# Layer 1's norm and slot 20's adds: a change of order in a hand-scheduled two-layer decoder kernel

## The chip, the cores and the metric

The kernel runs on one core of one Trainium2 chip. The metric is the device time of one execution in microseconds (us), the median of several runs. The engines of the core are TensorE (PE, the matmuls), VectorE (DVE), ScalarE (ACT), GpSimd (POOL) and SyncE (SP, which issues the loads here). They run at the same time and wait for one another by semaphores, each in the order of its own program.

## The reference

The input is x of 256 tokens by 1024 channels, f32. Two layers are added to it in turn.

```python
# layer 0
h = rms_norm(x, norm0_g)
a, bv, bg, z = split(h @ w_in0)             # 1024 | 1024 | 1024 | 2048 columns
ya = grouped(multiscale_pool(a), pool_w) * pool_scale
u  = causal_depthwise_conv(bv * sigmoid(bg), conv_w, 31 taps) + conv_b
yb = silu(layer_norm(u, cn_g, cn_b))        # norm over the 1024 channels
x  = x + (concat(ya, yb) * silu(z)) @ w_out0
# layer 1
h = rms_norm(x, norm1_g)                    # x * rsqrt(mean(x * x) + eps) * g
q, k, v, z = split(h @ w_in1)               # 1024 columns each
q, k = per-head rms_norm; o = causal attention with ALiBi, 16 heads of 64
x = x + (o * silu(z)) @ w_out1
```

## The kernel before

The activations lie channel by token: a tile is 128 channels by 256 tokens, and eight tiles make the 1024 channels. The weights come as 49 *units* of 1 MB (128 x 2048 f32), numbered in the order in which PE uses them. SP loads unit n into one of four raw buffers (L399), as soon as the unit four before it has been cut. Most units are *cut* into a rounded high part and the low rest, so that three fast products (high x high, high x low, low x high; L1077 to L1079) stand for one f32 product. ACT writes the high part (`cut_hi`, L461) and DVE the low one (`cut_lo`, L740), each in two halves. Five units are *native*: they stay f32 and are multiplied as such (L1111, L1137, L1185), and a native product of 256 columns is two instructions on PE, two *passes*. For four units the low part is made by a DMA that adds (`ADDED`: units 10, 21, 22 and 24): ACT writes the negated high part (L464), and POOL issues one adding DMA for each half (L426).

The units of interest are the four of `ZA` (17 to 20, layer 0's gate), `OA` (21 to 24) and `OB` (25 to 28), layer 0's output product, and `Z1` (29 to 32), layer 1's gate. From 33 on come pairs of q, k and v units with the attention between their steps. A unit of `Z1` has eight steps k of two products, six matmuls.

**The convolution.** Its 31 taps over eight tiles are spread over *slots*; slot n is the work that DVE and ACT do while PE is at unit n. A planner (`conv_plan`, L193) deals them out with assumed costs (`slot_work`). A *single* is one tap of one tile, multiplied and added on DVE (L856). A *product* is one tap of two tiles, multiplied on ACT (two instructions, L548) and added on DVE in one (an *add*, L860). From product 17 on, products have a ring of four buffers, so that product p waits for the add of product p - 4. A *fold* of the planner adds a side sum made by DMA (L853). Every engine goes through the planner's list of a slot in the order in which it stands.

**The end of layer 0.** After slot 21 DVE folds the eight tiles for the channel mean (`fold_mean`, L873, three instructions), and PE multiplies the result with a matrix of ones (`channel_mean`, L1200) behind the sixth product of unit 23 (`MEAN_AT`). DVE subtracts the mean (`centre`, L880, four instructions); ACT, which first casts unit 26 (`cut_hi(OB[1])`), squares the four pairs of tiles (L469); DVE folds the squares (`fold`, L767); and PE sums them over the partitions (`square_sums`, L1154) behind the third product of unit 24 (`SUM2_AT`). The root (L473), its reciprocal (L773) and the norm follow.

**Layer 1's norm.** Behind each pair of tiles of layer 0's output DVE adds the residual (L961), multiplies by the gain into H (L746), ACT squares the pair and writes H's high part, and DVE the low part (`low_h(1, m)`, L753). Units 29 and 30 (`EARLY[1]`) use this H, not yet divided by the root mean square, from `ya_hi` and `ya_lo`; DVE multiplies their results by the inverse root later (`scale_late`, L793), and ACT applies Silu in place (`late_gate`, L492). Units 31 and 32 use the divided H (`over_rms`, and `high_h(2, m)` on ACT). The sum of squares is made in three parts: DVE folds the squares of tiles 0 to 5 into tiles 0 and 1 (`fold(2, 3)`), and PE sums tiles 0 and 1 behind step 1 and tiles 6 and 7 behind step 2 of unit 29.

Of the kernel before, what the change touches and what calls it, by code (L numbers as in the profile page):

```python
# [20 lines left out]
ACT = mybir.ActivationFunctionType  # L21
# [18 lines left out]
BG = [2 * i for i in range(4)]  # L40
BV = [2 * i + 1 for i in range(4)]
A = [8 + g for g in range(4)]
ZB = [12 + i for i in range(4)]
PW = 16
ZA = [17 + i for i in range(4)]
# [3 lines left out]
KU = [33, 39]  # L49
# [74 lines left out]

STEPS = 48
CUT_HI_AT, CUT_LO_AT = (1, 7, 9, 15), (2, 8, 11, 15)
LAST_HI_AT, LAST_LO_AT = (1, 6, 7, 13), (2, 7, 8, 14)
# [43 lines left out]
def slot_work(n):  # L173

    dve, act = 0, 0.8 * len(side_items(n))
    if n + 2 not in NATIVE and n + 2 not in ADDED and n < OA[0]:
        dve, act = dve + 2.3, act + 1.9
    if n + 3 in ADDED[:-1]:
        act += 2.0 if n + 3 == OA[0] else 4.0
    if n - 1 in BV:  # L180
        dve, act = dve + 0.6, act + 1.0
    if n - 1 in A:
        dve += 0.75 * (n - A[0]) + 1.0
    if n - 1 in ZA:
        dve, act = dve + 0.8, act + 0.6
    if n in BG or n in A or n in ZB or n in ZA:
        act += 0.6
    if n in (ZB[0], PW):
        act += 0.7 if n == ZB[0] else 1.6
    return dve, act  # L190


def conv_plan():  # L193

    plan, last, used, count, before, late, folded = {}, {}, [], 0, None, None, []
    left = {pair: [k for k in range(1, TAPS) if k not in side_taps(pair)] for pair in range(4)}
    folds = [2 * pair + (SIDE_ITEMS + i) % 2 for pair in range(SIDE) for i in range(2)]
    dve_time = act_time = 0.0
    for n in range(BG[1], OA[0] + 1):
        plan[n] = []  # L200
        dve, act = slot_work(n)
        length = 6.9 if n in NATIVE else 5.75
        dve_time = min(dve_time, 2.0) + (DVE_SHARE if n < A[3] else DVE_LATE) * length - dve
        act_time = min(act_time, ACT_CARRY) + ACT_SHARE * length - act
        while dve_time > 0 or n == OA[0]:
            here = [pair for pair in left if left[pair] and CONV_PAIRS[pair][0] // 2 < n // 2]
            if not here:
                break
            pair = max(here, key=lambda p: (len(left[p]) - (2 if p == before else 0) - (0 if here == [p] or p < n // 2 - 1 else NEW_LAST), -p))
            before, k, tiles = pair, left[pair].pop(0), CONV_PAIRS[pair]  # L210
            if n == LATE_SLOT and late is None:
                late = len(used)
            free = pair < (n - 1) // 2
            last_ones = n == OA[0] and sum(map(len, left.values())) <= LAST_PRODUCTS
            if last_ones or act_time > 0.8 and free and n < OA[0] and n + 3 != SPARE:
                count += 1
                plan[n].append((tiles, k, len(used), max(last.get(c, 0) for c in tiles), count))
                used.append(count)
                dve_time, act_time = dve_time - 0.61, act_time - 0.8
                last.update({c: count for c in tiles})  # L220
            else:
                for c in tiles:
                    count += 1
                    plan[n].append(((c,), k, None, last.get(c, 0), count))
                    last[c] = count
                dve_time -= 0.8
        while folds and n >= BG[folds[0] // 2 + 1] + SIDE_ITEMS + len(folds) % 2:
            tiles = CONV_PAIRS[folds[0] // 2]
            count += 1
            plan[n].append((tiles, None, folds.pop(0), max(last[c] for c in tiles), count))  # L230
            folded.append(count)
            dve_time -= 0.61
            last.update({c: count for c in tiles})
    return plan, last, used, late, folded
# [4 lines left out]


MEAN_AT = 2, 0, 5
SUM2_AT = 3, 0, 2
EARLY = (BG[0],), (Z1[0], Z1[1])


def hybrid_trunk(nc, xT, w, vec, const, out):
    with ExitStack() as ctx:
# [204 lines left out]
        def _(act):  # L452
            def cut_hi(n, parts=(0, 1)):

                if n >= NU or n in NATIVE:
                    return
                act.wait_ge(raw_in[n % RAW], 16 * (n // RAW + 1))
                if slot_free(n):
                    act.wait_ge(unit_done, slot_free(n))
                for half in parts:  # L460
                    nc.scalar.copy(halves(w_hi, cut_slot(n), half), halves(raw, n % RAW, half)).then_inc(hi_cut, 1)  # L461
                    if n in ADDED:
                        act.wait_ge(hi_cut, 2 * cut_index(n) + half + 1)
                        nc.scalar.mul(halves(w_lo, cut_slot(n), half), halves(w_hi, cut_slot(n), half).bitcast(F32),  # L464
                                      -1.0).then_inc(minus_hi, 1)
# [5 lines left out]
            def take_root(source, n):  # L471
                act.wait_ge(rms_sum, n)
                nc.scalar.activation(root[:, :], source[:, 0:S], ACT.Sqrt, bias=eps[:, 0:1]).then_inc(root_ready, 1)  # L473
# [151 lines left out]
                high_h(1, m)  # L625
            cut_hi(Z1[1])
            take_root(bank[0], 3)
            cut_hi(Z1[2])
            for m in range(4):
                high_h(2, m)  # L630
            cut_hi(Z1[3])

            def head_exp(h):

# [30 lines left out]
                            heads_hi(4 * octet + i)  # L665

            for i, n in enumerate(Z1):
                if i > 1:
                    cut_hi(n + 2)
                to = SZ1[:, 2 * i:2 * i + 2, :]  # L670
                if n in EARLY[1]:
                    late_gate(1, i, to, ACT.Silu, sz1_ready)
                else:
                    act.wait_ge(unit_done, n + 1)
                    nc.scalar.activation(to, bank[n % 4][:, :].rearrange("p (c t) -> p c t", c=2),
                                         ACT.Silu).then_inc(sz1_ready, 1)
# [55 lines left out]
        def _(dve):  # L732
            def cut_lo(n, parts=(0, 1)):

                if n >= NU or n in NATIVE or n in ADDED:
                    return
                s = cut_index(n)
                for half in parts:
                    dve.wait_ge(hi_cut, 2 * s + half + 1)
                    nc.vector.tensor_tensor(halves(w_lo, cut_slot(n), half), halves(raw, n % RAW, half),  # L740
                                            halves(w_hi, cut_slot(n), half).bitcast(F32), ALU.subtract).then_inc(lo_cut, 1)

            def gained(layer, m):

                for c in (2 * m, 2 * m + 1):
                    last = nc.vector.tensor_scalar((H0, H)[layer][:, c, :], X[:, c, :], column((G0, G1)[layer] + c), None, ALU.mult)  # L746
                last.then_inc(h_ready, 1)
# [7 lines left out]

            folds = 0

            def fold(group, pairs):

                nonlocal folds  # L760
                steps = ((0, 2, 2), (0, 4, 2), (0, 6, 2), (0, 1, 1)) if pairs == 4 else ((0, 2, 2), (0, 4, 2))
                for i, (a, b, n) in enumerate(steps):
                    if i < 3:
                        dve.wait_ge(sq_ready, 4 * group + i + 2)
                    if i:
                        dve.wait_ge(folded, folds)
                    nc.vector.tensor_tensor(SQ[:, a:a + n, :], SQ[:, a:a + n, :], SQ[:, b:b + n, :],  # L767
                                            ALU.add).then_inc(folded, 1)
                    folds += 1
# [144 lines left out]
                    low_ya(i)  # L914

            centre()
            fold(1, 4)
            cut_lo(OB[1], (0,))
            take_inverse(2)
            dve.wait_ge(sq_ready, 8)  # L920
# [44 lines left out]
            for m in range(5):  # L965
                if m < 4:
                    residual(m, 0)
                    dve.wait_ge(x_updated, m + 1)
                    gained(1, m)
                if m:  # L970
                    low_h(1, m - 1)
                if m == 2:
                    fold(2, 3)
            cut_lo(Z1[1])
            take_inverse(3)
            cut_lo(Z1[2])
# [48 lines left out]
                        if s == values[i] + 3:  # L1025
                            heads_lo(4 * octet + i)

            for i, n in enumerate(Z1):
                if i > 1:
                    cut_lo(n + 2)  # L1030
                if n in EARLY[1]:
                    scale_late(1, i, SZ1[:, 2 * i:2 * i + 2, :])

            def qk_sums(r):

# [37 lines left out]
        def _(pe):  # L1073
# [178 lines left out]
            for n in Z1:  # L1252
                if n % 4 == 0:
                    pe.wait_ge(root_ready, 3)
                for k in range(KD):
                    channel_step(n, k, {Z1[0]: 1, Z1[2]: 2}.get(n))
                    if n == Z1[0] and k == 1:
                        square_sums(6, (0, 1), bank[0], False)
                    if n == Z1[0] and k == 2:
                        square_sums(0, (6, 7), bank[0], True)  # L1260

            def turn_qk(octet, isq, half):

# [181 lines left out]
```

## Time and profile before

| | |
|---|---|
| median of 3 runs | 329.43 us (329.25 to 330.02) |
| the profiled execution | 329.37 us |
| its span, from first to last instruction | 327.4 us |
| granted TensorE clock, share of full | 0.999 |
| busy: PE | 321.8 us, 98% of the span |
| busy: DVE | 261.1 us, 80% |
| busy: ACT | 235.8 us, 72% |
| busy: POOL | 51.2 us, 16% |

The busy time of an engine is the time in which at least one of its instructions ran. Matmuls are pipelined: a row's own length is longer than the distance to the next one, and the distance is what counts for the time. A row of the timeline may stand for several instructions on end; it then gives the start of the first, the length of all and their number.

### The profile page before, as it was taken

The page shows a single profiled execution, that of the slowest core. Times are in us where ns is not written, and L with a number is a line of the kernel's source. Part 1 is how long each engine was busy: PE and PEld are TensorE (multiplying, and loading weights), DVE is VectorE, ACT ScalarE, POOL GpSimd, SP SyncE. Part 2 cuts the span into 40 slices and gives each one's busy share as a digit, 9 for nine tenths or more (in the row PEclk, how much of TensorE's full clock was granted, in tenths as well). Part 3 has the DMA queues.
Part 4 walks back from the last instruction along what each step waited for, and adds up shares of the span by engine and source line. Part 5 has one row for each costly group of instructions (what it writes and reads, how often), then busy time and mean ns, then how long its engine had stood idle before and what let it go on. Part 6 is the DMA issues. An engine that isn't in the chain of part 4 may idle for free.

```text
span 327.4 us, 5849 instructions
## 1 busy us (share of the span) xinstructions
PE 321.8 (98%) x2244; PEld 295.5 (90%) x2244; DVE 261.1 (80%) x482; ACT 235.8 (72%) x436; POOL 51.2 (16%) x58
## 2 busy tenths in 40 slices
PE   8999999999999999998999999999999999999995
PEld 8899999999999999997999999988887777778885
DVE  2799989999999999999895898846556887758533
ACT  4687999997999889987766557814756667566630
POOL 0050024423224112120000000005500231400000
PEclk9999999999999999999999999999999999999999
DMA  7988478969999699984539244780635323200003
GB/s 275 413 278 355 156 265 224 203 148 344 346 328 214 122 411 292 217 270 93 249 143 397 104 148 152 279 322 13 243 130 166 132 103 129 114 2 0 2 0 130
DMA packets 12843, 64.79 MB, mean 198 GB/s; under 512 B 1424, under 2 KB 1552, under 8 KB 6544
## 3 DMA queue, kind: packets, MB, share of 16 engines
q1 hardware_dynamic: 8064, 53.78, 43.3%
q0 software_dynamic: 4608, 10.49, 17.7%
q8 instruction: 18, 0.29, 0.4%
q10 hardware_dynamic: 144, 0.15, 0.2%
q14 instruction: 9, 0.07, 0.1%
HBM read 52.88 MB, written 1.05 MB: 165 GB/s over the span
## 4 chain that ended last, share of the span: by engine, by line
PE 90%; ACT 4%; DVE 3%; issue 1%; POOL 0%; DVEq 0%; ACTq 0%; POOLq 0%
PE bank L1077 24%; PE bank L1078 23%; PE bank L1079 23%; PE bank L1111 4%; PE bank L1137 3%; PE bank L1185 2%; PE bank L1291 2%; PE bank L1318 2%; PE bank L1154 2%; PE bank L1145 2%; PE bank L1304 2%; ACT scratch L548 1%; DVE scratch L856 1%; ACT w_hi L461 1%; PE bank L1270 1%
## 5 line engine op out<-in xcount | busy, mean ns | idle before, releaser
L740 DVE TENSOR_TENSOR w_lo<-raw,w_hi 128x1024 fp32r<-128x1024 f32 x80 | 95.3, 1222 | 16.9 <-ACT w_hi L461 16.7
L461 ACT CAST w_hi<-raw 128x1024 fp32r<-128x1024 f32 x88 | 88.6, 1047 | 7.5 <-DMA raw<-w 3.8
L1077 PE MATMUL bank<-h_hi,w_hi 128*128 128x256 f32 x320 | 91.1, 285 | 0.0
L1079 PE MATMUL bank<-h_hi,w_lo 128*128 128x256 f32 x320 | 90.5, 283 | 0.0
L1078 PE MATMUL bank<-h_lo,w_hi 128*128 128x256 f32 x320 | 90.5, 283 | 0.0
L1078 PEld LDWEIGHTS bank<-h_lo,w_hi 128*128 128x128 f32 x320 | 61.4, 192 | 0.1
L1077 PEld LDWEIGHTS bank<-h_hi,w_hi 128*128 128x128 f32 x320 | 61.4, 192 | 0.1
L1079 PEld LDWEIGHTS bank<-h_hi,w_lo 128*128 128x128 f32 x320 | 61.4, 192 | 0.0
L856 DVE SCALAR_TENSOR_TENSOR scratch<-scratch,params 128x256 f32<-128x256 f32 x106 | 43.4, 482 | 0.2
L1077 PE MATMUL bank<-ya_hi,w_hi 128*128 128x256 f32 x144 | 42.6, 296 | 0.0
L1078 PE MATMUL bank<-ya_lo,w_hi 128*128 128x256 f32 x144 | 40.7, 282 | 0.0
L1079 PE MATMUL bank<-ya_hi,w_lo 128*128 128x256 f32 x144 | 40.7, 282 | 0.0
L1077 PE MATMUL bank<-w_hi,h_hi 128*128 128x512 f32 x96 | 39.2, 408 | 0.0
L1078 PE MATMUL bank<-w_lo,h_hi 128*128 128x512 f32 x96 | 37.6, 391 | 0.0
L1079 PE MATMUL bank<-w_hi,h_lo 128*128 128x512 f32 x96 | 37.5, 391 | 0.0
L548 ACT ACTIVATE scratch<-scratch,params 128x256 f32<-128x256 f32 x78 | 32.8, 504 | 0.0
L435 POOL DMA_DIRECT2D side_v<-side_ring x24 | 21.0, 905 | 73.9 <-ACT side_ring L528 52.8
L1077 PEld LDWEIGHTS bank<-ya_hi,w_hi 128*128 128x128 f32 x144 | 27.5, 191 | 2.0 <-issue 1.7
L1078 PEld LDWEIGHTS bank<-ya_lo,w_hi 128*128 128x128 f32 x144 | 27.5, 191 | 0.1
L1079 PEld LDWEIGHTS bank<-ya_hi,w_lo 128*128 128x128 f32 x144 | 27.5, 191 | 0.0
L860 DVE TENSOR_TENSOR scratch<-scratch 128x512 f32<-128x512 f32 x39 | 26.1, 690 | 1.0
L446 POOL TENSOR_SCALAR scratch<-scratch 128x8 f32<-128x8 f32 x8 | 5.1, 632 | 116.5 <-DVE scratch L1037 116.2
(106 smaller groups left out, 522.2 us busy)
## 6 DMA issues: line engine op xcount, KB each, us to landing
raw<-w SPq DMA_DIRECT2D x49, 1024.0 KB, 6.9
side_v<-side_ring POOLq DMA_DIRECT2D x24, 256.0 KB, 6.5
w_lo<-raw POOLq DMA_DIRECT2D x8, 512.0 KB, 7.3
X<-xT SPq DMA_DIRECT2D x2, 512.0 KB, 5.2
out<-X SPq DMA_DIRECT2D x4, 256.0 KB, 2.6
consts<-const SPq DMA_DIRECT2D x1, 290.0 KB, 13.3
params<-vec ACTq DMA_DIRECT2D x1, 149.0 KB, 4.9
```

Source lines behind the costliest of these rows:

```text
L435: pool.dma_start(side_v[:, pair, item % 2, :, :], side_home(pair, item), accum_op=ALU.add).then_inc(side_added[pair][item % 2], 16)
L461: nc.scalar.copy(halves(w_hi, cut_slot(n), half), halves(raw, n % RAW, half)).then_inc(hi_cut, 1)
L548: last = nc.scalar.mul(product_home(product)[:, i, :], U[:, c, k:k + S], column(CW + TAPS * c + k))
L740: nc.vector.tensor_tensor(halves(w_lo, cut_slot(n), half), halves(raw, n % RAW, half), halves(w_hi, cut_slot(n), half).bitcast(F32), ALU.s ...
L856: nc.vector.scalar_tensor_tensor(V[:, c, :], U[:, c, k:k + S], column(CW + TAPS * c + k), V[:, c, :], ALU.mult, ALU.add).then_inc(tap, 1)
L860: nc.vector.tensor_tensor(V[:, c:c + 2, :], V[:, c:c + 2, :], product_home(product), ALU.add).then_inc(tap, 1)
L1077: nc.tensor.matmul(dst, wh, ah, start=start, stop=False, skip_group_check=True)
L1078: nc.tensor.matmul(dst, wh, al, start=False, stop=False, skip_group_check=True)
L1079: return nc.tensor.matmul(dst, wl, ah, start=False, stop=stop, skip_group_check=True)
L1111: last = nc.tensor.matmul(dst, wr, (H if n else H0)[:, k, :], start=start, stop=stop, skip_group_check=True)
L1137: return nc.tensor.matmul(dst, wr, SZ[:, (KD if n in OB else 0) + tile, :], start=start and m % 2 == 0, stop=stop, skip_group_check=True)
L1145: nc.tensor.matmul(bank[7][:, 0:P], ones[:, :], ones[:, :], start=True, stop=True, skip_group_check=True)
```

## The change

Four things are changed, and the planner's costs with them.

- **Layer 1's sum.** DVE folds all eight squared tiles into one, in four steps that are now called in two parts (after pair 2 and after pair 3, the latter ahead of the last low part of H), and PE makes one product of it behind step 5 of unit 29.
- **Unit 31 is scaled late.** `EARLY[1]` takes in unit 31. It uses the undivided H, its result is scaled by DVE and gated by ACT like those of units 29 and 30, and the divided H is first used by unit 32.
- **Casts around the divided input.** ACT casts unit 32 ahead of the divided H's high parts in place of behind them, and units 33 and 34 right behind these, ahead of the gates; DVE cuts 33 and 34 between the second and the third late scaling. The Silu table is called for right behind the root.
- **The convolution's plan.** In slot 20 four taps have to stand in the plan before the first product may, so singles lead the adds, and the planner reckons 1.2 us less DVE work of other kinds for slot 20 and 0.8 us less of ACT for slot 16.

```diff
+SQUARE_FOLDS = (0, 2, 2, 2), (0, 4, 2, 3), (0, 6, 2, 4), (0, 1, 1, 4)
...
+    if n == ZA[3]:
+        dve -= 1.2
     if n in (ZB[0], PW):
-        act += 0.7 if n == ZB[0] else 1.6
+        act += 0.7 if n == ZB[0] else 0.8
...
-            if last_ones or act_time > 0.8 and free and n < OA[0] and n + 3 != SPARE:
+            if last_ones or act_time > 0.8 and free and n < OA[0] and n + 3 != SPARE and (n < ZA[3] or len(plan[n]) >= 4):
...
+SUM3_AT = 5
-EARLY = (BG[0],), (Z1[0], Z1[1])
+EARLY = (BG[0],), (Z1[0], Z1[1], Z1[2])
...  on ACT
             take_root(bank[0], 3)
+            prime(ACT.Silu)
             cut_hi(Z1[2])
+            cut_hi(Z1[3])
             for m in range(4):
                 high_h(2, m)
-            cut_hi(Z1[3])
+            cut_hi(KU[0])
+            cut_hi(KU[0] + 1)
...
             for i, n in enumerate(Z1):
-                if i > 1:
-                    cut_hi(n + 2)
...  on DVE
-            def fold(group, pairs):
+            def fold(group, first, last):
                 nonlocal folds
-                steps = ((0, 2, 2), (0, 4, 2), (0, 6, 2), (0, 1, 1)) if pairs == 4 else ((0, 2, 2), (0, 4, 2))
-                for i, (a, b, n) in enumerate(steps):
-                    if i < 3:
-                        dve.wait_ge(sq_ready, 4 * group + i + 2)
-                    if i:
+                for a, b, n, squares in SQUARE_FOLDS[first:last]:
+                    dve.wait_ge(sq_ready, 4 * group + squares)
+                    if first or (a, b) != SQUARE_FOLDS[first][:2]:
                         dve.wait_ge(folded, folds)
...
             centre()
-            fold(1, 4)
+            fold(1, 0, 4)
...
+                if m == 4:
+                    fold(2, 2, 4)
                 if m:
                     low_h(1, m - 1)
                 if m == 2:
-                    fold(2, 3)
+                    fold(2, 0, 2)
...
-            for i, n in enumerate(Z1):
-                if i > 1:
-                    cut_lo(n + 2)
-                if n in EARLY[1]:
-                    scale_late(1, i, SZ1[:, 2 * i:2 * i + 2, :])
+            for i, n in enumerate(EARLY[1]):
+                if i == 2:
+                    cut_lo(KU[0])
+                    cut_lo(KU[0] + 1)
+                scale_late(1, i, SZ1[:, 2 * i:2 * i + 2, :])
...  on PE
-                    channel_step(n, k, {Z1[0]: 1, Z1[2]: 2}.get(n))
-                    if n == Z1[0] and k == 1:
-                        square_sums(6, (0, 1), bank[0], False)
-                    if n == Z1[0] and k == 2:
-                        square_sums(0, (6, 7), bank[0], True)
+                    channel_step(n, k, {Z1[0]: 1, Z1[3]: 2}.get(n))
+                    if n == Z1[0] and k == SUM3_AT:
+                        square_sums(8, (0,), bank[0], True)
```

## Rows read from the trace of the kernel before

**Rows 1.** The page, its first part: busy us, share of the span, instructions.

```profile
PE 321.8 (98%) x2244; PEld 295.5 (90%) x2244; DVE 261.1 (80%) x482; ACT 235.8 (72%) x436; POOL 51.2 (16%) x58
```

**Rows 2.** Busy time of each engine by stage, with granted clock and DMA share.

```profile
core 0: us, PE busy (x) PEld busy (x) DVE busy (x) ACT busy (x) POOL busy (x), PEclk, DMA share, GB/s
122.80:149.20 26.40, 25.56 (x204) 24.92 (x203) 25.41 (x51) 23.56 (x39) 5.15 (x6) 1.00 1.00 259
149.20:291.00 141.80, 141.79 (x868) 122.64 (x869) 103.01 (x181) 90.88 (x161) 18.35 (x16) 1.00 0.45 165
```

**Rows 3.** The chain that ended last, from 120 to 150: start, us, what.

```profile
122.82 1.06 ACT w_hi L461
```

**Rows 4.** Timeline of PE around the channel mean: start, us, instruction, count, idle before.

```profile
147.33 1.03 PE L1137 MATMUL bank<-scratch,raw 128*128 128x256 f32 x4
149.21 0.67 PE L1200 MATMUL bank<-scratch,ones 128*128 128x256 f32 x2 [0.84 <-DVE scratch L873]
```

**Rows 5.** The chain that ended last: layer 1's sum, and one wide matmul.

```profile
186.09 0.86 PE bank L1154 x4
...
209.39 0.23 PE bank L1077
```

**Rows 6.** Timeline of PE at the start of unit 29.

```profile
184.49 0.28 PE L1077 MATMUL bank<-ya_hi,w_hi 128*128 128x256 f32 x1
184.60 0.28 PE L1078 MATMUL bank<-ya_lo,w_hi 128*128 128x256 f32 x1
```

**Rows 7.** Timeline of DVE from 181.5 to 210.5.

```profile
186.31 1.47 DVE L753 TENSOR_TENSOR ya_lo<-H,ya_hi 128x512 fp32r<-128x512 f32 x2
188.03 2.36 DVE L740 TENSOR_TENSOR w_lo<-raw,w_hi 128x1024 fp32r<-128x1024 f32 x2 [0.25 <-ACT w_hi L461]
...
198.15 1.47 DVE L753 TENSOR_TENSOR h_lo<-H,h_hi 128x512 fp32r<-128x512 f32 x2
```

**Rows 8.** Timeline of DVE from 145.9 to 156.5.

```profile
146.65 2.41 DVE L873 TENSOR_TENSOR scratch<-scratch 128x1024 f32<-128x1024 f32 x3 [0.23 <-DVE scratch L860]
...
149.91 2.48 DVE L880 TENSOR_TENSOR scratch<-scratch,bank 128x512 f32<-128x512 f32 x4 [0.25 <-PE bank L1200]
152.31 2.74 DVE L767 TENSOR_TENSOR scratch<-scratch 128x512 f32<-128x512 f32 x4
```

**Rows 9.** Timeline of DVE in slots 19 to 21.

```profile
127.27 4.05 DVE L856 SCALAR_TENSOR_TENSOR scratch<-scratch,params 128x256 f32<-128x256 f32 x10
...
133.96 4.69 DVE L860 TENSOR_TENSOR scratch<-scratch 128x512 f32<-128x512 f32 x6
...
143.92 2.50 DVE L860 TENSOR_TENSOR scratch<-scratch 128x512 f32<-128x512 f32 x4
```

**Rows 10.** Timeline of ACT in slot 20.

```profile
132.96 4.90 ACT L548 ACTIVATE scratch<-scratch,params 128x256 f32<-128x256 f32 x12
```

**Rows 11.** Timeline of PE at the sum of squares in unit 24.

```profile
155.10 0.70 PE L1154 MATMUL bank<-scratch,ones 128*128 128x256 f32 x2
```

**Rows 12.** Timeline of ACT from 148 to 156.5.

```profile
148.74 1.99 ACT L461 CAST w_hi<-raw 128x1024 fp32r<-128x1024 f32 x2 [2.63 <-issue]
150.64 2.42 ACT L469 ACTIVATE scratch<-scratch 128x512 f32<-128x512 f32 x4
153.08 1.28 ACT L480 ACT_TABLE_LOAD   x1
154.37 0.20 ACT L480 ACTIVATE primed<-eps 128x1 f32<-128x1 f32 x1
```

**Rows 13.** DMA: issues at 135, 141, 154.1 (us to landing); queue shares 138.7-140.7, 144.3-146.3.

```profile
raw<-w SPq DMA_DIRECT2D x1, 1024.0 KB, 8.2
...
raw<-w SPq DMA_DIRECT2D x1, 1024.0 KB, 7.3
...
raw<-w SPq DMA_DIRECT2D x1, 1024.0 KB, 4.9
...
q1 hardware_dynamic: 96, 0.79, 95.5%
...
q1 hardware_dynamic: 52, 0.43, 52.6%
```

## The prediction

> **What bounds the kernel now.** I read the page's busy times first: TensorE (PE) is busy 321.8 of 327.4 us [rows 1], so only less work on PE, or less idle time between PE's instructions, can shorten the span. The table by stage says where idle time is: from 122.8 to 149.2 PE is busy 25.56 of 26.40 us, and from there to 291 without a break [rows 2]. So there is one stall, 0.84 us, and the part around layer 1's input has none. The chain of waits leaves PE at 122.82 for ScalarE (ACT) [rows 3] and later goes on over VectorE (DVE). PE's own rows tell where it comes back: products from 147.33, then the channel mean L1200 at 149.21 with 0.84 us idle before it, ended by the last fold L873 [rows 4]. Four f32 passes there take 1.03 us, the last of them 0.38, so one follows the other after 0.216; the last started at 147.98 and the next could have started at 148.20. It started at 149.21: 1.0 us lost. The profiled execution took 329.37 us, 2.0 us more than its span; the median is 329.43, 0.06 above it. I make the sum against 329.37 and add the 0.06.
>
> **Layer 1's sum.** In unit 29 two groups of four f32 passes (L1154) take 0.86 us of the chain each; the row is that of the first [rows 5]. The change adds the last two square tiles and then the two halves on DVE, and leaves one product, two passes: 2 x 0.216 = 0.43. PE saves 1.72 - 0.43 = 1.29 us. PE has no idle time from there to 291 us [rows 2], so all of it reaches the end if nothing new is late. Three things could be, each reckoned in times of before:
>
> - Unit 29 starts at 184.49; a step of six matmuls 0.12 apart takes 0.72 us [rows 6]. The third low pair ends near 187.0 (186.31 + 0.69) [rows 7]; step 4, which wants it, now starts at 187.36, not 1.7 us later: 0.2 us to spare if a signal takes 0.15, as from the fold's end at 149.06 to 149.21 [rows 4, 8]. The folds come next on DVE, 186.91 to 187.60 and 187.70 to 188.12 (0.69 as every add of two tiles, 0.42 as the one-tile fold that ends the mean's, which is 2.41 less 1.23, 0.69 and two hand-overs [rows 8]); the sum behind step 5 wants them at 188.80: 0.5 to spare. The fourth low pair ends at 188.73, wanted by step 6 at 189.23: 0.35.
> - The root comes later, at 189.4 (the second pass at 189.02, and 0.42 as from L1200's second pass to the centring at 149.91 [rows 4, 8]), but the divided input is now wanted by unit 32, at 184.49 + 3 x 5.74 + 0.43 = 202.14, where unit 31 wanted it at 184.49 + 2 x 5.74 + 1.72 = 197.69 (a unit is eight steps). DVE's series is: low halves of unit 30, reciprocal, unit 31, division, before from 188.03 to 199.62 (198.15 + 1.47), now the same pieces from 188.64 to 200.2 [rows 7]; two halves of unit 32 (1.14 apart, two taking 2.36 with a last one of 1.22), two scalings (0.60), two halves of unit 33 and the first of 34: 200.14 + 2.28 + 1.20 + 2.28 + 1.22 = 207.12. Unit 33 starts at 184.49 + 4 x 5.74 + 0.43 = 207.90 and waits for that half: 0.6 us to spare with the signal.
> - Unit 31's gate: one more DVE scaling (0.68) takes the place of an ACT read of the bank. It is queued behind unit 34's casts, so ACT, at the head of its queue, waits for it from about 204.6 to 209.0; the casts of units 35 and 36 queue behind it. They start at about 210.1. Four casts of about 1 us and the last low half behind them end near 215.3. They are wanted when unit 35 starts, 48 matmuls of 0.23 [rows 5] after unit 33, at 218.9: over 3 us to spare, so nothing. ACT's Silu table load, 1.28 us like the others [rows 12], only moves ahead of unit 31's cast, which has over 2 us to spare.
>
> So the term is -1.29; if one margin of 0.2 to 0.6 is missed, some 0.3 of it is lost.
>
> **Slot 20.** Before, slot 20's six adds start with ACT's products: 4.69 us for six, 0.80 apart, ACT's pace of two multiplications (12 in 4.90) [rows 9, 10]. The four of slot 21, ready in time, take 2.50, 0.60 apart [rows 9]. Worked out from the planner, the change swaps two single taps for an add in slot 16 (0.19 us less DVE work, which vanishes in the wait for unit 19's cast), puts two more singles in slot 19 (+0.79, single taps being 0.397 apart by ten in 4.05), and gives slot 20 four singles ahead of six adds, and slot 21 ten items in place of fourteen. Slot 20's first add starts near 136.0 in place of 133.96; the fifth product needs the buffer of the first add, so ACT waits from 136.2 to 136.8: everything ACT does to the end of slot 21 is 0.6 us later. DVE's adds then run 0.60 apart without a gap, slot 21 begins 0.25 us late and has four singles (1.59) less: the fold of the mean starts 1.3 us earlier, at 145.34, and ends at 147.75. With 0.15 for the signal that is 0.3 us ahead of PE's 148.20. The stall at the mean goes.
>
> **Where that stall goes.** Next PE wants the sum of squares, L1154 at 155.10 [rows 11]; the last square fold ended at 152.31 + 2.74 = 155.05 [rows 8]. So that wait was already tight, and a PE 1.0 us earlier waits there unless the folds come 1.0 earlier. Before them: centring (149.91 for 2.48, so 1.0 earlier now) and ACT's four squares, which start at 150.64 because ACT is casting unit 26 from 148.74, after 2.63 us idle [rows 8, 12]. That idle time ends with unit 26's load, issued between 141 and 142 and landed after 7.3 us [rows 13]. The change doesn't bring it forward. With the squares where they were, the second ends 1.2 us behind 150.64, at 151.87, and the first fold starts at 151.98 in place of 152.31: the chain gains 0.33 us and no more.
>
> Worse, the load shares the DMA engines with the add of unit 24's first half, which POOL issues when ACT has written it, so now 0.6 us later. Alone the load's queue moved 0.79 MB in 2 us, beside the add 0.43 [rows 13]; 0.6 us more of sharing costs it 0.6 x (1 - 0.43 / 0.79) = 0.27 us. So this term is -0.33 + 0.27; I take -0.1. Its bounds: a load issued at 154.2, without an add beside it, took 4.9 us, one that ran beside several took 8.2 [rows 13]. With 4.9 the centring is the limit and the gain is the full 1.0; with 8.2 the load is 0.9 later and the chain loses 0.6. In the rows the load's queue has 52.6% of the engines' time beside the add. The Trainium skill ("DMA: Bandwidth & Descriptors", Queues, rings and completion order) says that an engine takes one packet in turn from each queue row that has work; by that rule the load would get about half for as long as the add lasts, which the trace bears out.
>
> Sum: 329.37 - 1.29 - 0.1 = 327.98, with 0.06 for the median 328.0 us.
>
> **Rivals.** *The whole stall is saved.* The load of unit 26 lands as much earlier as the centring: for it, the add now starts later and may leave the load alone at first; against it, the add is still issued before the load or beside it, so that the two run side by side to the load's end. 329.43 - 1.29 - 1.01 = 327.1. Chance 0.15.
>
> *The load lands late*, up to the 8.2 us of unit 25's: 329.43 - 1.29 + 0.57 = 328.7. For it the 0.6 us above, and that so long a load has been seen; against it that only one add is in flight here, where unit 25's load had several beside it. Chance 0.13.
>
> *ACT is held up by the moved table switch.* If a switch cost as much again as its row, 1.28 us more, unit 31's high half and the whole DVE series behind it would be 1.28 later, 0.65 past the margin before unit 33: 328.0 + 0.65 = 328.65. Against it: the load at 153.08 took 1.28 and the next activation started at 154.37, with nothing between [rows 12]. Chance 0.07. The Trainium skill ("ScalarE: Activation LUTs", What ACT_TABLE_LOAD costs) gives 1283 ns for the load and about 1380 ns for a drain, 2.66 in all; by that the result would be near 328.7. The trace agrees on the load and shows no drain.
>
> *Slower:* DVE's series before unit 33 becomes the bound. Its place is the first low half of unit 34, its price 1 us for each us past the 0.6 spare; the kernel is slower than before once the series is 0.6 + 1.4 = 2.0 us later than reckoned, measurably so at 2.7. For it: it is one chain with hardly a gap, longer by two folds, and now begun later. Against: 2.7 us is more than two cast halves, and no row shows such a loss. At 2.7 us late the time is 330.1. Chance 0.05.
>
> That slot 20's order doesn't remove the stall at all would cost nothing, since the wait at 155.10 sets PE anyway. That the layer 1 sum's saving is eaten on the spot, by folds that come 1.1 to 1.5 us late and so 0.6 to 1.0 past their 0.5 spare, would leave 328.6 to 329.0; chance 0.05. The forecast keeps 0.55.
>
> **Numbers.** The forecast alone is 327.6 to 328.5. The range 327.0 to 329.0 takes in the full saving, the late load and the table case, and leaves out the slower one. No change is within 0.2% (0.66 us, what a measurement of this kernel can tell): 328.77 to 330.09. Faster: 0.55 + 0.15, and a good third of the 0.25 held by the cases that end near 328.7, 0.79; slower 0.05; same 0.16.
>
> **What will show it.** Right: one L1154 group of two passes in unit 29 and no idle time before it; L1200 without idle time; a new wait of 0.7 to 1.0 us at L1154 in unit 24, with unit 26's cast still starting at 148.5 to 149.1; units 31 to 33 without a gap. Wrong: unit 26's cast starting before 148 (then about 327), PE idle ahead of unit 33 or inside unit 29, or a stall in the attention part, where nothing is idle now.

## The result and the profile after

The changed kernel takes 327.07 us (median of 4 runs, 326.89 to 327.49) against 329.38 in the same comparison: ratio 0.9926, 95% interval 0.9914 to 0.9938, so 2.3 us less by the medians. The profiled execution took 326.89 us, its span is 325.1. The direction was forecast, the size was not: 1.4 us were forecast. One term of the sum, the -0.1 for where slot 20's stall goes, is the miss.

The table by stage of the changed kernel, for the stages of [rows 2] (the second ends at 289.00 here, 2.0 us earlier), shows PE busy throughout:

```profile
122.80:149.20 26.40, 26.40 (x209) 25.98 (x208) 25.62 (x52) 24.46 (x40) 5.17 (x6) 1.00 0.98 261
149.20:289.00 139.80, 139.80 (x861) 120.82 (x861) 103.29 (x183) 90.40 (x161) 18.37 (x16) 1.00 0.47 170
```

The 0.84 us of idle time before the channel mean are gone, and no other took their place. PE's timeline around the mean, the sum of squares in unit 24, and layer 1's sum, which answer to [rows 4, 5, 11]:

```profile
146.87 1.46 PE L1143 MATMUL bank<-scratch,raw 128*128 128x256 f32 x6
148.16 0.59 PE L1206 MATMUL bank<-scratch,ones 128*128 128x256 f32 x2
...
153.86 0.28 PE L1085 MATMUL bank<-ya_hi,w_lo 128*128 128x256 f32 x1
154.05 0.70 PE L1160 MATMUL bank<-scratch,ones 128*128 128x256 f32 x2
...
187.75 0.59 PE L1160 MATMUL bank<-scratch,ones 128*128 128x256 f32 x2
```

The mean starts at 148.16, where 149.21 stood. The sum of squares starts at 154.05, 0.19 behind the product ahead of it: the wait of 0.7 to 1.0 us that the forecast put there isn't there. Layer 1's sum is one group of two passes.

The timeline of DVE in slots 19 to 21 and behind them answers to [rows 8, 9]:

```profile
127.25 4.83 DVE L860 SCALAR_TENSOR_TENSOR scratch<-scratch,params 128x256 f32<-128x256 f32 x12
...
136.00 3.68 DVE L864 TENSOR_TENSOR scratch<-scratch 128x512 f32<-128x512 f32 x6
...
145.31 2.41 DVE L877 TENSOR_TENSOR scratch<-scratch 128x1024 f32<-128x1024 f32 x3 [0.23 <-DVE scratch L864]
...
148.80 2.48 DVE L884 TENSOR_TENSOR scratch<-scratch,bank 128x512 f32<-128x512 f32 x4 [0.48 <-PE bank L1206]
151.19 2.80 DVE L771 TENSOR_TENSOR scratch<-scratch 128x512 f32<-128x512 f32 x4
```

All of this is as it was worked out: the six adds start at 136.00 and take 3.68 us, not 4.69, and the fold of the mean starts at 145.31 (forecast 145.34). The squares' folds start at 151.19, straight behind the centring, not at 151.98 behind ACT's squares. ACT's timeline, for [rows 10, 12], tells why:

```profile
132.94 3.30 ACT L553 ACTIVATE scratch<-scratch,params 128x256 f32<-128x256 f32 x8
136.71 1.71 ACT L553 ACTIVATE scratch<-scratch,params 128x256 f32<-128x256 f32 x4 [0.48 <-DVE scratch L864]
...
147.95 1.99 ACT L466 CAST w_hi<-raw 128x1024 fp32r<-128x1024 f32 x2 [1.27 <-issue]
149.85 2.18 ACT L474 ACTIVATE scratch<-scratch 128x512 f32<-128x512 f32 x4
```

ACT does wait for the first add, from 136.2 to 136.71. But unit 26's cast starts at 147.95, not at 148.74 or later: its load came earlier. The timeline of SP and POOL has the load of unit 26 and the add of unit 24's first half:

```profile
141.03 0.33 SPq L404 DMA_DIRECT2D raw<-w  x1
...
141.23 0.86 POOL L431 DMA_DIRECT2D w_lo<-raw  x1 [7.52 <-ACT w_lo L469]
```

The DMA view of the stretch from 141 to 142 has what the two took to land, for [rows 13]:

```profile
raw<-w SPq DMA_DIRECT2D x1, 1024.0 KB, 6.9
w_lo<-raw POOLq DMA_DIRECT2D x1, 512.0 KB, 8.9
```

In the kernel before, the timeline of SP and POOL had the add first:

```profile
140.66 0.86 POOL L426 DMA_DIRECT2D w_lo<-raw  x1 [6.93 <-ACT w_lo L464]
...
141.37 0.33 SPq L399 DMA_DIRECT2D raw<-w  x1
```

So the order of the two is turned round. The add moved back by 0.57 us, as reckoned, and with that it fell behind the load, which moved 0.34 ahead. What SP waited for, from 139 to 143.5, in the kernel before and in the changed one:

```profile
SPq L396 <- DMA w_lo<-raw: 5.6, 1, 5.6
...
SPq L401 <- DMA w_lo<-raw: 5.2, 1, 5.2
```

The load goes into unit 22's raw buffer, and so it goes out when the second add of unit 22 has landed. That add went out at 132.88 in the kernel before and at 132.85 in the changed one, and took 8.4 and 8.1 us. No edit aims at this landing, and it differs from one execution to the next.

### The profile page after: what moved, and what is told of

Read it like the earlier page. It is cut to its first block, busy times and chain, and to the rows that moved or that the text cites. A ratio compares the mean times of both kernels' runs of the same rounds, so it can differ in the third digit from the quotient of the medians.

```text
span 325.1 us, 5845 instructions
## 1 busy us (share of the span) xinstructions
PE 320.1 (98%) x2238; PEld 294.0 (90%) x2238; DVE 261.4 (80%) x484; ACT 236.7 (73%) x439; POOL 51.3 (16%) x58
## 4 chain that ended last, share of the span: by engine, by line
PE 97%; DMA 1%; DVE 0%; ACT 0%; issue 0%
PE bank L1083 27%; PE bank L1084 26%; PE bank L1085 26%; PE bank L1143 4%; PE bank L1117 4%; PE bank L1191 2%; PE bank L1295 2%; PE bank L1322 2%; PE bank L1308 2%; PE bank L1160 1%; DMA X<-xT 1%; PE bank L1274 1%; DVE X L965 0%; ACT scratch L474 0%; PE bank L1206 0%
## 5 line engine op out<-in xcount | busy, mean ns | idle before, releaser
L1083 PE MATMUL bank<-h_hi,w_hi 128*128 128x256 f32 x304 | 86.6, 285 | 0.0
L1085 PE MATMUL bank<-h_hi,w_lo 128*128 128x256 f32 x304 | 86.0, 283 | 0.0
L1084 PE MATMUL bank<-h_lo,w_hi 128*128 128x256 f32 x304 | 86.0, 283 | 0.0
L1084 PEld LDWEIGHTS bank<-h_lo,w_hi 128*128 128x128 f32 x304 | 58.3, 192 | 0.1
L1083 PEld LDWEIGHTS bank<-h_hi,w_hi 128*128 128x128 f32 x304 | 58.3, 192 | 0.1
L1085 PEld LDWEIGHTS bank<-h_hi,w_lo 128*128 128x128 f32 x304 | 58.3, 192 | 0.0
L1083 PE MATMUL bank<-ya_hi,w_hi 128*128 128x256 f32 x160 | 46.9, 293 | 0.0
L1084 PE MATMUL bank<-ya_lo,w_hi 128*128 128x256 f32 x160 | 45.2, 282 | 0.0
L1085 PE MATMUL bank<-ya_hi,w_lo 128*128 128x256 f32 x160 | 45.2, 282 | 0.0
L1083 PEld LDWEIGHTS bank<-w_hi,h_hi 128*128 128x128 f32 x96 | 18.0, 188 | 5.6 <-issue 2.3
```

Of the source, the lines that this page charges most:

```text
L1083: nc.tensor.matmul(dst, wh, ah, start=start, stop=False, skip_group_check=True)
L1084: nc.tensor.matmul(dst, wh, al, start=False, stop=False, skip_group_check=True)
L1085: return nc.tensor.matmul(dst, wl, ah, start=False, stop=stop, skip_group_check=True)
```

## The experiments

Times are medians, ratios are to the kernel before in the same comparison (329.42 us in each). "More than the changed kernel" is against its 327.07.

**Plan alone.** The kernel before with the planner's edits.

```diff
+    if n == ZA[3]:
+        dve -= 1.2
-        act += 0.7 if n == ZB[0] else 1.6
+        act += 0.7 if n == ZB[0] else 0.8
-   ... and n + 3 != SPARE:
+   ... and n + 3 != SPARE and (n < ZA[3] or len(plan[n]) >= 4):
```

> The kernel before with the planner's part of the change alone (slot 20's singles first). Theory A (the load of unit 26 sets the squares, and it now goes out ahead of the add of unit 24's first half, as in the profile of after: load at 141.03, add at 141.23, landing near 147.9): the whole stall at the mean is saved, about 328.4 us, 1.0 less than before. Rival B (the forecast's: the load lands near 148.7 as before and the squares give most of it back): 329.0 to 329.3, with a wait of 0.7 to 1.0 us at the sum of squares in unit 24. Rival C (the saving at the mean comes only together with layer 1's part): no change, 329.4.

Measured: 328.39 us, ratio 0.9968 (0.9956 to 0.9981), 1.03 less. The load goes out at 141.27, the add at 141.26, and the load takes 6.4 us; unit 26's cast starts at 147.78 and PE doesn't wait. The whole stall is saved with no help of layer 1's part, though the load went out only 0.10 us sooner than in the kernel before: its 6.4 us are 0.9 less than the 7.3 there. The forecast's reading (B) and C fall.

**Layer 1 alone.** The changed kernel with these edits undone.

> The changed kernel with the planner's part undone, so layer 1's part alone. Theory A: three products of two passes less, 6 x 0.216 = 1.29 us: 328.1 us, with the stall of 0.84 us at the mean as before. Rival B (layer 1's part brings more than its passes, for instance by a tighter order of casts, and the convolution's plan less): below 327.8.

Measured: 328.07 us, ratio 0.9958 (0.9946 to 0.9971), 1.35 less, with 0.9 us of waiting left at the mean, as A has it. The two parts add up: 1.03 + 1.35 = 2.38, and both together gave 329.42 - 327.07 = 2.35.

**The load held behind the add**, in the changed kernel; only SP's wait is added.

```diff
+                if n == 26:
+                    sp.wait_ge(product_ready, 37)
                 sp.dma_start(raw[:, n % RAW, :], ...)
```

> The changed kernel, with SP's load of unit 26 made to wait for the first product of slot 21, so that it goes out near 141.8, about 0.55 us behind the add of unit 24's first half in place of 0.2 us ahead of it. Theory A (whoever is queued first goes first, and the load loses its lead): the load takes 7.3 us or more and lands at 149.1 or later, the cast and the squares follow, and the sum of squares waits: 0.9 to 1.2 us more than the changed kernel, about 328.1. Rival B (only the lateness of the issue counts, the order doesn't): landing after the same 6.9 us at 148.7, 0.6 us more, about 327.7. Rival C (the squares don't set PE): no change, 327.1.

Measured: 328.20 us, ratio 0.9965 (0.9953 to 0.9977), 1.13 more than the changed kernel. The load goes out at 141.89, 0.59 behind the add, and takes 7.3 us. The timeline of ACT, DVE and PE in this run:

```profile
149.30 1.99 ACT L468 CAST w_hi<-raw 128x1024 fp32r<-128x1024 f32 x2 [2.55 <-issue]
...
152.38 0.69 DVE L773 TENSOR_TENSOR scratch<-scratch 128x512 f32<-128x512 f32 x1 [1.07 <-ACT scratch L476]
...
155.25 0.70 PE L1162 MATMUL bank<-scratch,ones 128*128 128x256 f32 x2 [1.08 <-DVE scratch L773]
```

This is the wait that the forecast had drawn, with its three links: the cast behind the load, the folds behind the squares, PE at the sum of squares behind the folds, 1.08 us. Everything in the forecast's chain holds, given the order that it took for granted. C falls. B is off in size: the load went out 0.86 us later than in the changed kernel, not 0.6, so that by lateness alone unit 26's cast would have come near 148.8; it came at 149.30.

**The add held behind the load**, in the kernel before.

```diff
                     pool.wait_ge(minus_hi, 2 * i + half + 1)
+                    if n == 24 and half == 0:
+                        pool.wait_ge(product_ready, 37)
```

> The kernel before, with the add of unit 24's first half held until the second product of slot 21, so that it goes out near 142.0, about 0.6 us behind the load of unit 26 in place of 0.7 us ahead. Theory A: the load takes 6.9 us or less in place of 7.3 and unit 26's cast starts near 148.2 or earlier; the add's first packets wait for the load, so that it lands 8.5 to 9.5 us after its issue; the time stays 329.4, since there the centring behind the late mean sets the folds. Rival B (the order doesn't count): the cast starts at 148.7 as before and the add takes 7.7 us.

Measured: 329.51 us, ratio 1.0002 (0.9992 to 1.0012): no change, as expected. The load took 5.8 us and the cast started at 147.74, a microsecond sooner than in [rows 12], and it bought nothing, since there the centring behind the late mean sets the folds. B falls by the load: it goes out within 0.03 us of that in the run before this one, at 141.86, and lands 1.5 us sooner, at 147.66 in place of 149.19. Of the transfers up to 146 the add is what differs: it goes out at 142.73 here and at 141.30 there. The add took 7.4 us, not the 8.5 to 9.5 expected: it went out 0.87 behind the load, and so, as I read it, had less of the load to wait out.

**Unit 31 divided again**, the rest as changed.

```diff
-EARLY = (BG[0],), (Z1[0], Z1[1], Z1[2])
+EARLY = (BG[0],), (Z1[0], Z1[1])
...  on DVE: cut_lo of units 33 and 34 stands behind the two late scalings that are left
-                    channel_step(n, k, {Z1[0]: 1, Z1[3]: 2}.get(n))
+                    channel_step(n, k, {Z1[0]: 1, Z1[2]: 2}.get(n))
```

> The changed kernel, but unit 31 uses the divided input again (its gate read from the bank by ACT as before); the casts and the single sum stay. Theory A (the single sum makes the root 0.6 us later against a PE that is 1.3 us earlier, so the divided input is late for unit 31 and not for unit 32): unit 31 starts near 195.35 and its first low part is there at 195.98 plus 0.15, so PE waits 0.8 us before unit 31: 327.9 us. Rival B (the input had room): no change, 327.1.

Measured: 327.81 us, ratio 0.9950 (0.9938 to 0.9962), 0.74 more than the changed kernel. The timeline of PE and DVE:

```profile
195.36 0.28 PE L1084 MATMUL bank<-ya_hi,w_lo 128*128 128x256 f32 x1
196.25 0.35 PE L1082 MATMUL bank<-h_hi,w_hi 128*128 128x256 f32 x1 [0.61 <-DVE h_lo L759]
...
195.41 0.69 DVE L759 TENSOR_TENSOR h_lo<-H,h_hi 128x512 fp32r<-128x512 f32 x1
```

0.89 us from one matmul to the next in place of 0.12, at the place and of the size expected; B falls.

**One table switch more.**

```diff
             take_root(bank[0], 3)
+            prime(ACT.Sigmoid)
             prime(ACT.Silu)
```

> The changed kernel with one table switch more on ACT (a call for Sigmoid ahead of the one for Silu), which holds ACT's casts of units 31 and on back by 1.48 us (1.28 and 0.20). Theory A (the series on DVE has 0.7 us to spare before unit 33): the low half of unit 31 comes 1.25 us later, all behind it too, and PE waits 0.6 us before unit 33: 327.6 to 327.7 us. Rival B (by a drain on top of each load, a switch holds ACT up 2.9 us): PE waits 2.0 us there, 329.1. Rival C (there is room): no change, 327.1.

Measured: 327.58 us, ratio 0.9952 (0.9936 to 0.9968), 0.51 more than the changed kernel. The timeline of ACT, DVE and PE:

```profile
188.88 1.28 ACT L485 ACT_TABLE_LOAD   x1
190.17 0.20 ACT L485 ACTIVATE primed<-eps 128x1 f32<-128x1 f32 x1
190.38 1.28 ACT L485 ACT_TABLE_LOAD   x1
191.67 0.20 ACT L485 ACTIVATE primed<-eps 128x1 f32<-128x1 f32 x1
191.78 2.93 ACT L466 CAST w_hi<-raw 128x1024 fp32r<-128x1024 f32 x3
...
200.37 2.35 DVE L747 TENSOR_TENSOR w_lo<-raw,w_hi 128x1024 fp32r<-128x1024 f32 x2
...
201.01 0.28 PE L1086 MATMUL bank<-ya_hi,w_lo 128*128 128x256 f32 x1
201.69 0.36 PE L1084 MATMUL bank<-h_hi,w_hi 128*128 128x256 f32 x1 [0.40 <-issue]
```

A switch costs 1.50 us from load to load, all of it in its two rows, so B falls, and C with it. The size is A's, the place isn't: PE loses 0.56 us before unit 32. The profile names no releaser for that wait; I put it down to unit 32's own first low half, which ends at 200.37 + 1.22 = 201.59, 0.10 ahead of PE's start. It has as little room as unit 34's (in the changed kernel it ends at 199.09 + 1.22 = 200.31, and unit 32 starts at 201.13). Having waited there, PE is late enough not to wait before unit 33. I had not reckoned that margin in the forecast.

**The casts in the order of before**, with unit 31's late scaling and the single sum kept.

```diff
-            cut_hi(Z1[3])
             for m in range(4):
                 high_h(2, m)
-            cut_hi(KU[0])
-            cut_hi(KU[0] + 1)
+            cut_hi(Z1[3])
...          for i, n in enumerate(Z1):
+                if i > 1:
+                    cut_hi(n + 2)
...  and cut_lo likewise on DVE
```

> The changed kernel with the casts in the order of the kernel before (unit 32's behind the divided input, 33 and 34 each ahead of one of the last two gates); unit 31's late scaling and the single sum stay. Theory A (ACT then waits at unit 31's gate with unit 34's cast queued behind it, until about 208.1, so unit 34's first low half comes near 210.4 where unit 33 wants to start at 206.9): PE waits 3 to 3.6 us before unit 33: 330.2 to 330.7 us, slower than the kernel before. Rival B (the order of the casts only tidies up): 327.1 to 327.5.

Measured: 332.76 us, ratio 1.0104 (1.0091 to 1.0117): 5.7 more than the changed kernel and slower than before. The timeline of PE (this execution is 0.8 us late from unit 0 on, for a late first load):

```profile
207.55 0.28 PE L1085 MATMUL bank<-h_hi,w_lo 128*128 128x256 f32 x1
211.38 0.77 PE L1083 MATMUL bank<-w_hi,h_hi 128*128 128x512 f32 x1 [3.55 <-DVE w_lo L746]
211.95 0.63 PE L1084 MATMUL bank<-w_lo,h_hi 128*128 128x512 f32 x1
212.37 0.63 PE L1085 MATMUL bank<-w_hi,h_lo 128*128 128x512 f32 x1
```

The table by stage around it; the last three columns are the granted clock, the DMA share and GB/s:

```profile
207.50:211.30 3.80, 0.33 (x3) 0.12 (x2) 2.17 (x4) 2.89 (x4) 0.00 (x0) 0.97 0.60 211
211.30:214.70 3.40, 3.32 (x8) 2.67 (x9) 3.39 (x4) 3.40 (x5) 0.00 (x0) 0.53 0.46 154
214.70:220.00 5.30, 5.30 (x25) 4.35 (x24) 2.31 (x3) 0.49 (x1) 0.00 (x0) 1.00 1.01 403
```

The wait came where A put it and took 3.7 us (3.83 from matmul to matmul, less 0.12). What A didn't have is what follows: behind the idle stretch matmuls stand 0.43 apart in place of 0.23 until 214.5, some seven of them, and to 214.75 that is 1.5 us more. The two come to 5.2, which is what this execution lost beside its late start; the other 0.5 by the medians isn't accounted for. B falls: the order of the casts isn't tidying up. Once unit 31's gate waits for DVE, unit 34's cast must not stand behind it.

**Layer 1's sum in four products**, the rest as changed.

```diff
-                if m == 4:
-                    fold(2, 2, 4)
...
-                    if n == Z1[0] and k == SUM3_AT:
-                        square_sums(8, (0,), bank[0], True)
+                    if n == Z1[0] and k == 1:
+                        square_sums(6, (0, 1), bank[0], False)
+                    if n == Z1[0] and k == 2:
+                        square_sums(0, (6, 7), bank[0], True)
```

> The changed kernel with layer 1's sum of squares in four products as before (behind steps 1 and 2 of unit 29, and without the two last folds). Theory A (the saving of layer 1's part is the six passes and nothing else): 1.29 us more than the changed kernel, 328.4. Rival B (the casts' order brings something by itself): less than 1.0 more.

Measured: 328.36 us, ratio 0.9967 (0.9955 to 0.9979), 1.29 more than the changed kernel. The six passes are all that layer 1's part gains; B falls.

## Why the prediction was wrong, point by point

- *What bounds the kernel.* Right. PE lost 1.0 us in one stall, and the 2.35 us gained are that stall (1.03, plan alone) and the passes (1.29 to 1.35).
- *Layer 1's sum, -1.29.* Right: 1.29 more without it, 1.35 as a part by itself. The three margins held. Unit 33 was put at 207.90 in times of before; it started at 206.89, and 207.90 less the 1.0 us of the other term is 206.9. Late unit 31 and the cast order gain nothing themselves; they are what lets the passes through: without the one 0.74 us are lost, without the other 5.7.
- *Slot 20.* Right to 0.1 us: first add at 136.00, ACT's wait of 0.5 us, the mean's fold at 145.31, no stall at the mean.
- *Where that stall goes, -0.1.* Wrong: it is -1.03. The step that failed is "Worse, the load shares the DMA engines with the add of unit 24's first half, ... so now 0.6 us later", with the 0.27 us of longer sharing drawn from it. The chain behind the load was right, as the run with the load held back shows (1.08 us of waiting at the sum of squares). But I moved the add by 0.6 and left the order as it was; and "The change doesn't bring it forward" took the load's issue and its 7.3 us as given, without asking what sets either. The trace of the kernel before had both issues: the add at 140.66 and the load at 141.37, 0.71 apart. A shift of 0.6 brings their starts nearly level, and the add's issue takes POOL 0.86 us against SP's 0.33, so that the load's issue ends first. In the changed kernel the load leads by 0.20, in the plan alone the two go out together, and in both the load's data come first. Where the sharing was to cost 0.27 us, unit 26's cast came 0.8 sooner in the changed kernel (0.34 for the load's earlier issue, the rest for its shorter time) and 1.0 sooner in the plan alone, nearly all of it for the shorter time. It wasn't the luck of one execution: five more runs have the new plan and hold nothing back, and PE waits at the sum of squares in none of them.
- *The rival "the whole stall is saved"* (0.15) is what happened, at the 327.1 that it gave. I argued against it that the two would run side by side to the load's end; in the changed kernel POOL's queue moved nothing from 142 to 145, while the loads' moved 0.71 MB.
- *The table switch.* Rightly held unlikely: 1.28 and 0.20 us, and no drain, in the run with one more. The Trainium skill ("ScalarE: Activation LUTs", What ACT_TABLE_LOAD costs) gives 1283 ns for the load, which agrees, and about 1380 ns of drain, which no row here shows.
- *The slower rival.* Its place was real: the run with the casts as before waits just there and is slower than the kernel before. It was rightly given little chance, since the change moves the casts.

The issues and what the load and the add took, by run, ordered by how far the load goes out behind the add. The third column compares the ends of the two issues, 0.33 and 0.86 us long:

| run | load behind add, us | by the issues' ends, us | load, us | add, us |
|---|---|---|---|---|
| add held behind load | -0.87 | -1.40 | 5.8 | 7.4 |
| changed kernel | -0.20 | -0.73 | 6.9 | 8.9 |
| unit 31 divided again | -0.03 | -0.56 | 6.5 | 8.9 |
| plan alone | 0.01 | -0.52 | 6.4 | 8.9 |
| sum in four | 0.01 | -0.52 | 6.4 | 8.9 |
| one table switch more | 0.13 | -0.40 | 6.6 | 9.2 |
| casts as before | 0.22 | -0.31 | 6.5 | 9.1 |
| load held behind add | 0.59 | 0.06 | 7.3 | 7.7 |
| before | 0.71 | 0.18 | 7.3 | 7.7 |
| layer 1 alone | 1.07 | 0.54 | 7.5 | 5.7 |

One execution each. A load that starts 0.13 or 0.22 behind the add still keeps its lead, so the turn lies between 0.22 and 0.59. The order of the issues' ends fits all ten rows; that it is the ends which decide wasn't tested by itself. Layer 1 alone and the kernel before have the same program here, and differ here in when unit 22's add landed.

## What to carry to other kernels

When an edit shifts one transfer by a fraction of a microsecond, compare issue with issue, ends included, before adding any sharing, and ask what releases each: a shift that passes a neighbour changes who goes first, and here that counted for more than the overlap. A saved stall reaches the end only if every later wait of that engine moves too, so follow it to the next wait and name the load behind that. And where a new wait enters an engine's queue, look first at what stands behind it: here the casts' new order gained nothing by itself and was worth 5.7 us.

## What the runs showed of the hardware that was not expected

- Two transfers that go out close together don't always share. The DMA view from 142 to 145 of the changed kernel, where the add had gone out at 141.23, has the loads' queue alone:

```profile
q1 hardware_dynamic: 89, 0.71, 87.8%
```

In the layer 1 part alone, with the load 1.07 us behind the add, the same view has POOL's queue nearly alone:

```profile
q0 software_dynamic: 121, 0.50, 104.7%
q1 hardware_dynamic: 5, 0.03, 2.6%
```

  With the load 0.59 us behind, both moved, 0.40 MB and 0.20 MB (51 packets and 48). The Trainium skill ("DMA: Bandwidth & Descriptors", Queues, rings and completion order) has each engine take packets in turn from all queue rows with work. The run with 0.59 agrees; the other two show one of the two served nearly alone, the one whose issue ended over 0.5 us ahead, and why isn't settled here.
- In the run with the casts as before, an idle stretch of 3.6 us on PE cost another 1.5 us behind it: the granted clock was 0.53 from 211.3 to 214.7, about the lower of its two levels (1.2 of 2.4 GHz), and 1.00 from 214.7 on. Behind the stall of 1.08 us in the run with the load held back it stayed at 1.00.
